# MLA's queries and keys made by channels, with DSA's norm, index banks and last steps rearranged

**Trace summary.** One profiled execution on the slowest core, in us unless ns is written; L12 is line 12 of the kernel. 1 busy time (PEld: TensorE's weight loads), 2 busy tenths in 40 slices (PEclk: granted clock), 3 DMA queues, 4 the chain that ended last, 5 costly groups with the idle time before them and its releaser, 6 DMA issues.

```text
span 2847.8 us, 35690 instructions
## 1 busy us (share of the span) xinstructions
PE 2684.6 (94%) x14874; PEld 2293.1 (81%) x14874; DVE 972.6 (34%) x1624; ACT 1420.4 (50%) x1759; POOL 1971.5 (69%) x432
## 2 busy tenths in 40 slices
PE   6789988799999999999999999999899999999998
PEld 4668976589888778888889888888678888877887
DVE  6665559444211353112122211212241131244312
ACT  4544453354544464445446544544555454446543
POOL 3557754287688665887876588787528878764785
PEclk8989989899999999999999999999899999999999
DMA  8577655265465433555544355554416555543453
GB/s 328 191 269 267 261 209 183 76 218 189 154 220 192 177 133 130 196 192 192 192 164 185 126 206 192 192 192 163 163 39 218 189 190 194 190 163 119 169 188 117
DMA packets 80389, 521.75 MB, mean 183 GB/s; under 512 B 8908, under 2 KB 9292, under 8 KB 24420
## 3 DMA queue, kind: packets, MB, share of 16 engines
q1 hardware_dynamic: 80228, 519.47, 50.6%
HBM read 518.38 MB, written 1.05 MB: 182 GB/s over the span
## 4 chain that ended last, share of the span: by engine, by line
PE 79%; DVE 10%; ACT 6%; DMA 2%; POOL 2%; issue 1%; SPq 0%; DVEq 0%; ACTq 0%
PE acc L511 14%; PE acc L550 13%; PE mb L488 10%; PE cb L488 10%; PE cb L463 9%; PE mb L490 5%; PE cb L490 5%; ACT whi L1082 2%; POOL wlo L2332 2%; PE mb L603 2%; DVE AR L1801 2%; PE acc L808 1%; DMA raw<-in_w 1%; PE acc L463 1%; DMA AR<-in_a 1%
## 5 line engine op out<-in xcount | busy, mean ns | idle before, releaser
L2332 POOL TENSOR_TENSOR wlo<-raw,whi 128x2048 fp32r<-128x2048 f32 x428 | 1971.3, 4616 | 852.8 <-ACT whi L1082 752.7
L1082 ACT ACTIVATE whi<-raw 128x2048 fp32r<-128x2048 f32 x428 | 818.2, 1914 | 627.1 <-PE cb L488 247.4
L511 PE MATMUL acc<-whi,ARR 128*128 128x512 f32 x1312 | 365.8, 391 | 2.7 <-DVE ARR L1751 2.7
L488 PE MATMUL mb<-hT,whi 128*128 128x512 f32 x1280 | 334.1, 393 | 1.6 <-DVE ARR L1751 1.6
L488 PE MATMUL cb<-hT,whi 128*128 128x512 f32 x1280 | 335.4, 393 | 0.0
L463 PE MATMUL cb<-hT,whi 128*128 128x256 f32 x1536 | 283.1, 286 | 7.9 <-DVE cb L1816 7.9
L511 PEld LDWEIGHTS acc<-whi,ARR 128*128 128x128 f32 x1312 | 245.4, 188 | 54.9 <-issue 4.8
L550 PE MATMUL acc<-whi,hT 128*128 128x512 f32 (+2 forms) x928 | 264.1, 393 | 12.4 <-POOL wlo L2332 8.3
L488 PEld LDWEIGHTS mb<-hT,whi 128*128 128x128 f32 x1280 | 230.2, 189 | 45.2 <-issue 4.4
L488 PEld LDWEIGHTS cb<-hT,whi 128*128 128x128 f32 x1280 | 229.6, 189 | 40.5
L463 PEld LDWEIGHTS cb<-hT,whi 128*128 128x128 f32 x1536 | 241.0, 193 | 16.5 <-issue 15.9
(11 more groups left out here) (299 smaller groups left out, 3411.0 us busy)
## 6 DMA issues: line engine op xcount, KB each, us to landing
raw<-in_w SPq DMA_DIRECT2D x436, 1024.0 KB, 4.8
AR<-in_a SPq DMA_DIRECT2D x80, 512.0 KB, 5.5
gb<-in_lng SPq DMA_DIRECT2D x12, 512.0 KB, 5.7
gb<-in_lnb SPq DMA_DIRECT2D x12, 512.0 KB, 6.6
gb<-in_normg SPq DMA_DIRECT2D x8, 512.0 KB, 6.7
x<-in_x SPq DMA_DIRECT2D x1, 1024.0 KB, 9.2
out<-x SPq DMA_DIRECT2D x2, 512.0 KB, 2.7
cn<-in_cn SPq DMA_DIRECT2D x1, 560.0 KB, 6.6
```

Of the source, the lines that this page charges most:

```text
L488: ins = pe.matmul(to[j], wh[:, w], hT[:, k, :], start=k == 0, stop=k == 7)
L511: ins = pe.matmul(acc[:, 2 * t + c, 0:c1 - c0], xs[y], a[:, kk * width + c0:kk * width + c1], start=first and kk == 0 and m == 0, stop=las ...
L1082: ac.activation(whi[i % NH][:, :], raw[u % NR][:, :], ACT.Copy).then_inc(*up(s_hi, ("hi", i)))
L2332: po.tensor_tensor(wlo[i % NH][:, :], raw[(i + NADA) % NR][:, :], whi[i % NH][:, :].bitcast(F32), ALU.subtract).then_inc(*up(s_lo, ("lo", i)))
```

**Timings so far.**

- Measured time, median of 3: 2845.79 us
- Profiled execution: time, span: 2849.64 us, 2847.8 us
- TensorE busy: 2684.6 us (94%)
- GpSimd busy: 1971.5 us (69%)
- ScalarE busy: 1420.4 us (50%)
- VectorE busy: 972.6 us (34%)
- Mean granted TensorE clock: 0.973 of full speed
- MLA in the trace: its first product ends about 2008 us, its scores begin at 2059.73 us

**Computes.**

```python
def layer_norm(x, g, b):
    mu = jnp.mean(x, axis=-1, keepdims=True)
    var = jnp.mean(jnp.square(x - mu), axis=-1, keepdims=True)
    return (x - mu) * lax.rsqrt(var + LN_EPS) * g + b

def mla_mixer(x, w_dqkv, q_norm_g, w_uq, kv_norm_g, w_ukv, w_out, cos_m, sin_m):
    cq, ckv, k_rope = jnp.split(x @ w_dqkv, [384, 384 + 256], axis=-1)
    q = (rms_norm(cq, q_norm_g) @ w_uq).reshape(B, S, 16, 64 + 32)
    q_nope, q_rope = q[..., :64], apply_rope(q[..., 64:], cos_m, sin_m)
    kv = (rms_norm(ckv, kv_norm_g) @ w_ukv).reshape(B, S, 16, 64 + 64)
    k_nope, v = kv[..., :64], kv[..., 64:]
    k_rope = apply_rope(k_rope[:, :, None, :], cos_m, sin_m)
    q = jnp.concatenate([q_nope, q_rope], axis=-1)
    k = jnp.concatenate([k_nope, jnp.broadcast_to(k_rope, (B, S, 16, 32))], axis=-1)
    o = causal_block_attention(q, k, v, (64 + 32) ** -0.5)
    return o.reshape(B, S, 1024) @ w_out
```

**Change tried.** MLA's unturned queries and its keys come out with channels in the rows, so they need no turn; the weights are now the stationary side. The turned (rotary) channels of four heads lie in 128 rows, in an order that `turned_place` gives, and their scores are a second product of 32 rows, summed into the first. The rotary key is kept four times over. MLA's score steps now go in pairs, with eight buffers for turned shares instead of four, and five steps run among the products of the values. Units are awaited one at a time. The two latent scalings lose their extra copies.

For the norms ahead of DSA and MLA, tile 1 stays in PSUM (the accumulator) as tile 0 does, and GpSimd no longer holds a unit back there. DSA's index parts take turns in four banks instead of two. DSA's steps 12 to 14 move from before the output product to beside it.

```diff
+def turned_place(hd):
+    return hd // 8 * 2 + hd % 4 // 2, 32 * (hd // 4 % 2 + hd % 2 * 2)
...
+        def in_psum(b, t):
+            return t == 0 or b < LAST and STAGES[b] in ("dsa0", "dsa1", "mla")
...
-        m_qk, m_qT, m_kT, m_scr = arena(3072, 4096, 4096, 2048)
+        m_qT, m_kT, m_qrT, m_krT, m_kr, m_os, m_sm, m_pt, m_qr, m_T = arena(2048, 2048, 1024, 256, 256, 1024, 2048, 2048,
+                                                                            1024, 1024)
...
-        paired = {"dsa0": True, "dsa1": True, "fox": True, "mla": False}
...
+              "mla": [m_sm[:, 512 * i:512 * i + 512] for i in range(4)]}
+        PT = {"dsa0": d_PT, "dsa1": d_PT, "fox": f_PT, "mla": [v[:, 512 * i:512 * i + 512] for v, n in ((m_pt, 4), (m_qr, 2), (m_T, 2)) for i in range(n)]}
...
         def steps(name):
-            if paired[name]:
-                return [((s, s + 1) if s % 2 == 0 and s < 16 else (), (s - 3, s - 2) if s % 2 and s > 2 else ())
-                        for s in range(18)]
-            return [((s,) if s < 16 else (), (s - 3,) if s > 2 else ()) for s in range(19)]
+            return [((s, s + 1) if s % 2 == 0 and s < 16 else (), (s - 3, s - 2) if s % 2 and s > 2 else ()) for s in range(18)]
...
-        started = {"dsa0": 11, "dsa1": 11, "fox": 18, "mla": 0}
+        started = {"dsa0": 11, "dsa1": 11, "fox": 18, "mla": 5}
...
             if name == "mla":
-                before = S(0, 1, 2, 3)
-                for i in range(6):
-                    before += S(4 + i) + W(i)
-                before += T(0, 0) + S(10) + W(6) + S(11) + W(7) + S(12) + W(8) + T(0, 1)
-                rest = []
-                for i in range(9, 14):
-                    rest += S(4 + i) + W(i)
-                return before, rest + T(1, 0) + S(18) + W(14, 15) + T(1, 1)
-            return (W(0, 1, 2, 3) + S(11) + W(4, 5, 6, 7) + S(12) + T(0, 0) + S(13) + T(0, 1) + S(14),
-                    S(15) + W(8, 9) + S(16) + W(10, 11) + S(17) + W(12, 13) + T(1, 0) + W(14, 15) + T(1, 1))
+                return (S(5) + W(0, 1) + S(6) + W(2, 3) + S(7) + T(0, 0) + S(8) + W(4, 5) + S(9) + W(6, 7) + S(10) + T(0, 1),
+                        S(11) + W(8, 9) + S(12) + S(13) + W(10, 11) + S(14) + T(1, 0) + S(15) + W(12, 13) + S(17) + W(14, 15)
+                        + T(1, 1))
+            return (W(0, 1, 2, 3) + S(11) + W(4, 5, 6, 7) + T(0, 0) + T(0, 1),
+                    S(12) + S(13) + W(8, 9) + S(14) + S(15) + W(10, 11) + T(1, 0) + W(12, 13) + S(17) + W(14, 15) + T(1, 1))
...
-                                        start=True, stop=name != "fox")
+                                        start=True, stop=name.startswith("dsa"))
+                    if name == "mla":
+                        for i, o in zip(parts, to):
+                            t, h0 = order[name][i]
+                            hd, nk = h0 + 2 * j, 128 * (t + 1)
+                            g, r = turned_place(hd)
+                            ins = pe.matmul(o[:, j * 256:j * 256 + nk], m_qrT3[r:r + 32, g, t * 128:t * 128 + 128],
+                                            m_krT[r:r + 32, 0:nk], start=False, stop=True)
...
                 def index():
                     for i0 in range(0, 16, 2):
-                        to = [claim(bank("cb"), (name, "i", i)) for i in (i0, i0 + 1)]
+                        kind = ("cb", "mb")[i0 // 2 % 2]
+                        to = [claim(bank(kind), (name, "i", i)) for i in (i0, i0 + 1)]
...
                 beside = turn_low(0)
                 rows_units(((0, 1, 2), (3, 4, 5), (6, 7)), *hk, ready, (name, "d"), first=True, last=True, width=672,
-                           between=lambda: turn(n, 1), beside=beside, after=84, every=6)
+                           between=lambda: turn(n, 1), beside=beside, after=63, every=3)
...
-                def turn_heads(key, t, ready):
-                    for i0 in range(0, 16, 4):
-                        to = claim(bank("mb"), (key, t, i0))
-                        ready()
-                        for j in range(4):
-                            ins = pe.transpose(to[0:96, j * 128:j * 128 + 128], m_qk4[:, t, i0 + j, :], ident)
-                        ins.then_inc(*up(s_mm, ("full", (key, t, i0))))
-                us = [unit() for _ in range(3)]
+                def turned_queries(t):
+                    h, wh, wl = rot
+                    to = claim(bank("cb"), ("mqr", t))
+                    low(t)
+                    for k in range(3):
+                        for m, (w, y) in enumerate(((wh, m_lh), (wl, m_lh), (wh, m_ll))):
+                            ins = pe.matmul(to, y[:, k, t * 128:t * 128 + 128], w[:, k * 512:k * 512 + 512],
+                                            start=k == 0 and m == 0, stop=k == 2 and m == 2)
+                    ins.then_inc(*up(s_mm, ("full", ("mqr", t)), *([("unit", h)] if t else [])))
+                def queries(j, t):
+                    h, wh, wl = unturned[j]
+                    to = claim(("acc", 2 * t + j), ("mqn", j, t))
+                    for g in range(4):
+                        for k in range(3):
+                            w = slice(k * 512 + g * 128, k * 512 + g * 128 + 128)
+                            for m, (a, y) in enumerate(((wh, m_lh), (wh, m_ll), (wl, m_lh))):
+                                ins = pe.matmul(to[:, g * 128:g * 128 + 128], a[:, w], y[:, k, t * 128:t * 128 + 128],
+                                                start=k == 0 and m == 0, stop=k == 2 and m == 2)
+                    ins.then_inc(*up(s_mm, ("full", ("mqn", j, t)), *([("unit", h)] if t else [])))
+                def turn_queries(t):
+                    to = claim(bank("mb"), ("mqrT", t))
+                    q.wait_ge(*on("mrope", t))
+                    for j in range(4):
+                        ins = pe.transpose(to[:, j * 128:j * 128 + 128], m_qr3[:, t, j * 128:j * 128 + 128], ident)
+                    ins.then_inc(*up(s_mm, ("full", ("mqrT", t))))
+                rot = unit()
+                turned_queries(0)
+                unturned = [unit()]
+                queries(0, 0)
+                for _ in turn_low(1):
+                    pass
+                unturned.append(unit())
+                queries(1, 0)
+                to = claim(bank("mb"), ("mkrT",))
+                q.wait_ge(*on("mkrope", 1))
                 for t in range(2):
-                    for j, (h, wh, wl) in enumerate(us):
-                        to = claim(bank("cb"), ("uq", j, t))
-                        low(t)
-                        for k in range(3):
+                    ins = pe.transpose(to[:, t * 128:t * 128 + 128], m_kr3[:, t, :], ident)
+                ins.then_inc(*up(s_mm, ("full", ("mkrT",))))
+                turn_queries(0)
+                turned_queries(1)
+                for j in range(2):
+                    queries(j, 1)
+                h, wh, wl = unit()
+                for g in range(4):
+                    to = claim(("acc", g), ("mkn", g))
+                    for j in range(2):
+                        for k in range(2):
+                            w = slice(k * 1024 + g * 256 + j * 128, k * 1024 + g * 256 + j * 128 + 128)
+                            for m, (a, y) in enumerate(((wh, m_lh), (wh, m_ll), (wl, m_lh))):
+                                ins = pe.matmul(to[:, j * 256:j * 256 + 256], a[:, w], y[:, 3 + k, :],
+                                                start=k == 0 and m == 0, stop=k == 1 and m == 2)
+                    ins.then_inc(*up(s_mm, ("full", ("mkn", g)), *([("unit", h)] if g == 3 else [])))
+                    if g == 0:
+                        turn_queries(1)
+                def score_ready(s):
+                    t, h0 = order[name][s]
+                    q.wait_ge(*on("mqn", h0 // 8, t))
+                    q.wait_ge(*on("mkn", h0 // 4))
+                    q.wait_ge(*on("mqrT", t))
+                    q.wait_ge(*on("mkrT"))
+                h, wh, wl = unit()
+                for t in range(2):
+                    for c in range(2):
+                        for s in ((0, 1), (2,), (3,), (4,))[2 * t + c]:
+                            step(name, s, "cb", score_ready)
+                        to = claim(("acc", 2 * t + c), ("mv", t, c))
+                        for k in range(2):
                             for m, (w, y) in enumerate(((wh, m_lh), (wl, m_lh), (wh, m_ll))):
...
-                for t in range(2):
-                    turn_heads((name, "qT"), t, lambda: [q.wait_ge(*on("mqr", t)), q.wait_ge(*on("mqn", 2, t))])
...
+                                ins = pe.matmul(to, y[:, 3 + k, t * 128:t * 128 + 128],
+                                                w[:, k * 1024 + c * 512:k * 1024 + c * 512 + 512],
+                                                start=k == 0 and m == 0, stop=k == 1 and m == 2)
+                        ins.then_inc(*up(s_mm, ("full", ("mv", t, c)), *([("unit", h)] if t and c else [])))
                 finish(n, name, "cb", score_ready)
```

(178 more changed lines are left out.)

1 line of the change is left out of this document (removed).

**Outcome.** Change in run time: -0.29%.

The changed kernel takes 2839.79 us (median of 10 runs, 2835.89 to 2842.11), the kernel before 2847.78 us beside it: ratio 0.9971, 95% interval 0.9961 to 0.9981. It is faster by 8 us; 20 were forecast, and the time lies at the upper end of the range, 2812 to 2841 us.

The account below looks back on a forecast made before the run. TensorE was taken to bound the kernel, stopped by short waits and below full clock. About 13 us from MLA plus about 9 from GpSimd's hold and index banks, less 2 for tile 1's norm, gave 2826 us, between 2812 and 2841.

Parts of the forecast that it names:

- 13 us from MLA: In MLA: 14 idle microseconds and about 5 from the clock, against about 6 us more TensorE work.
- 7 from the rest: GpSimd's hold and the index banks: about 9 us more gained, less 2 for tile 1's norm.
- a narrow product: TensorE in MLA: a narrow instruction takes about 0.11 us, a 512-wide product about 0.23 us in a row.
- the query products: MLA's unturned queries: 144 products of 128 columns where 36 of 512 stood, so 8 us become 16.
- the 18 idle microseconds: TensorE's idle time in 77 us, from MLA's first product's end to the last part before the output product.
- about 5 from the higher clock: In MLA: about 5 us gained because TensorE's granted clock, 0.84 and 0.91 of full speed, rises.
- 14 of 18 idle microseconds: In MLA: the share of TensorE's 18 us of idle time counted as gained.
- 32 added instructions: MLA's scores: 32 small products more, with narrow scores adding 4 us.
- the hold on GpSimd: Ahead of DSA, MLA and DSA: its removal takes most of three waits of 2.8 us, 8.3 us together.
- the index banks: DSA's index parts: four banks take most of 3.6 us of waits.
- tile 1's norm in PSUM: Norms ahead of DSA and MLA: costs 2 us, as tile 1's norm now waits for its square.
- DSA's moved steps: Beside DSA's output product: they fill it but leave nothing between last turned result and that product; counted as nothing.

**Why the prediction was right in direction and missed most of the gain.**

The main cause of the measured outcome: the change gains 18 us outside the mixer of MLA (13.5 us in the two DSA stages, 4.7 us in MLA's first product), and MLA's new mixer gives about 10 us of it back. With the old mixer and all other parts of the change the kernel took 2831.54 us, 0.9934 of the kernel before; the whole change took 0.9971. The new mixer loses in the attention, at half clock and in waits, more than it gains ahead of it. Two misses partly cancelled: the forecast had 13 us from MLA and 7 from the rest. That the measured time still lies inside the range, at its edge, is therefore luck in part.

- Forecast: a narrow product costs about 0.11 us, so the query products grow from 8 to 16 us, and MLA wins from waits all the same; 13 of the 18 idle microseconds that it counted lay ahead of the scores. Up to the scores this was right, and the waits vanished altogether: from the end of MLA's first product to the first score 51.6 us became 27.7 us, at a clock of 1.00 against 0.85. The 24 products of the values, some 6 us, moved out of that stretch. The query products lay 0.11 us apart (144 in four runs of 4.0 us).
- Forecast: "about 5 from the higher clock", a term with no working behind it, with 14 of 18 idle microseconds, so that MLA gains about 13 us. This is the step that failed: the clock in the attention fell and its waits grew. From the end of its first product MLA took 119.3 us instead of 111.7. The attention (from the first score to the next stage) went from 60.1 to 91.6 us; its granted clock fell from 0.93 to 0.76, and 10.3 us of it were waits, against 5.3 before. The prediction looked at what the change removed (turns, single steps) and took for granted that the score products would run on at 0.11 us; it also counted 32 added instructions, where 32 fp32 products are 64. At half clock a group of four 256-wide instructions, on 64 or on 32 rows, took 1.15 us, 0.29 us each; without the 32-row products, which leaves the rotary part of the scores out, the kernel took 2827.21 us.
- Why the attention is long: few rows and the paired order, together. With the order of before put back (single steps, none among the products of the values), and the few rows kept, TensorE waited 0.4 us in 102.1 us of attention and still ran 60 us of it at half of its clock; the kernel took 2854.86 us. With the score products laid over all 128 rows and the paired order kept, the clock rose to 0.85 and the waits from 10.3 to 15.2 us; the kernel took 2843.05 us. With both undone the attention took 62.7 us at full clock and the kernel 2818.04 us, as was expected before that run. (Laid over 128 rows the scores mix heads; these two kernels measure a cause and can't be kept.) Either cause alone hides the gain from removing the other. In the paired order TensorE waits for copies that ScalarE makes after the exponentials of two parts, and those wait for scores that TensorE has only just finished: in the changed kernel one pair of scores ended at 2061.6 us, the exponentials ran from 2063.1 to 2065.4 us, and the wait of 2.4 us that TensorE had in the meantime ended at 2066.8 us, behind the copies.
- What stays open is which property of the narrow products holds the clock down. With the 32-row products left out and the paired order kept, 64-row scores ran at 0.87, no lower than scores over 128 rows in that order (0.85). In that order it is, then, the 32-row products or the changes between 64 and 32 rows; no run separates these two.
- That the half clock costs time was shown from the other side: 36 full products whose result is thrown away, put ahead of the turns of shares, raised the clock of the attention from 0.76 to 0.92 and shortened the stage from 140.9 to 134.4 us.
- The Trainium skill (TensorE: Matmul & The Clock Gate, Part 1) says that the clock follows how busy TensorE has lately been. The kernel before fits it: behind a wait of 6.1 us 512-wide products lay 0.43 us apart, later 0.23 us. The 60 us at half clock with TensorE busy in every microsecond, in the kernel with few rows and the old order, do not fit it, if busy is read as the profile's column; here the measurement decides. The Trainium skill (TensorEngine Tiling (Array Packing), Tiling Modes) says that a change of tiling mode, as from 64 to 32 rows, drains the engine. The traces lean the same way: at the full clock eight score instructions of 64 rows and 256 columns in a row took 1.06 us, 0.13 each, where no 32-row products stood among the scores, and 0.16 each in groups of four with 32-row groups between.
- Forecast: the hold on GpSimd costs three waits of 2.8 us, the index banks 3.6 us in all, less 2 us for tile 1's norm in PSUM: about 7 us net. Too small. In the DSA stages the turn of tile 1 begins 9.8 us after that of tile 0 instead of 12.8 and 13.7; of the 2 us for the norm in PSUM only a wait of 0.7 us behind that turn shows. The index scores begin 3.7 and 4.8 us earlier in the stage and last 15.4 us instead of 18.4 and 17.1. The wait of 2.8 us had also been followed by work at half clock, which the sum left out: the eight turns behind it took 1.9 to 2.0 us and now take 1.1, and MLA's first product stood at 0.87 before and at 1.00 after. The hold was worth 4 to 5 us a stage.
- Forecast: DSA's moved steps count as nothing. From the first score to the next stage's first turn the two stages took 67.3 and 65.9 us before, 66.7 and 66.3 us after. In each a wait of 2.9 us for a turned result's bank is gone, one of 1.1 us has become 2.2, and waits of 0.7 and 0.4 us are new. Right: the moved steps give no part of the gain that shows.

**What to carry to other kernels.**

When a product over many rows is split into two over fewer, price the stretch at both clocks, and look whether any full products are left in it to keep the clock up. TensorE can be busy without a pause and still stand at half clock, so a sum of instruction times taken from full-clock rows can be out by two. Where two changes meet in one stretch (order and shape of the products), undo both: undoing either alone said that it didn't matter, or that it helped.

**What the runs showed of the hardware that was not expected.**

TensorE stayed at half clock for 60 us with no wait at all, on scores of 64 and 32 rows, turns and 64-wide products, and was at full clock throughout the same list of instructions with the scores on 128 rows. Scores of 64 rows alone, in the paired order, left the clock at 0.87, as high as scores over 128 rows in that order (0.85). A score product on 128 rows and 256 columns, two instructions, took 0.43 us at the full clock; on 64 or 32 rows, one product after another, 1.15 us at half clock, which is more than twice as long.
